# First projection weights cut by output channels, two tiles normalised in halves, and new orders of work for the first block on every engine

### Which function is being tuned?

```python
def reference(x, ...):
    h = layer_norm(x, ln_in_g, ln_in_b)                  # x: (1, 2048, 1024) float32
    mix = hybrid_mixer(h, ...)
    h = layer_norm(ALPHA * h + mix, ln1_g, ln1_b)
    return layer_norm(ALPHA * h + conv_gated_ffn(h, ...), ln2_g, ln2_b)

def hybrid_mixer(x, ...):
    z = x @ w_in + b_in                                  # 1024 -> 5 * 512
    q, k, v, xl, gl = jnp.split(z, [512, 1024, 1536, 2048], axis=-1)
    y_attn = chunk_band_attention(q, k, v, rel_table)
    xl = causal_dwconv(xl, lconv_w, lconv_b)             # width 4
    r = sigmoid(xl @ w_a + b_a); i = sigmoid(xl @ w_x + b_x)     # in 8 blocks of 64
    a = exp(-8 * r * softplus(-lam))
    h = scan(a, sqrt(1 - a * a) * (i * xl))              # h_t = a_t * h_(t-1) + u_t
    y = concatenate([y_attn, h * gelu(gl)], axis=-1)
    return y @ w_out + b_out
```

### Which lines change?

The weights of the first projection (jobs 0 to 3) are stored by groups of 128 output channels, each job one group with all 8 contraction tiles, where they were two contraction tiles with all 512 channels; so a product of the first block waits for one job and not for four. Tiles 0 and 1 are both normalised in two column halves, the first on ACT and the second on DVE, where ACT did tile 0 and DVE tile 1. POOL makes the low parts of jobs 0, 1 and 3, where it made that of job 3. The second tile of block 1 is loaded ahead of job 3. The lists of PE, ACT, DVE and POOL for units 0 to 3 are written out in a new order; from unit 4 on they are as before.

```diff
@@ -83,7 +83,7 @@
 HID = 4
 KEEP = 4
 
-POOL_JOBS = {3, JOB_V[1], JOB_V[3], JOB_OUT + 5, JOB_OUT + 7}
+POOL_JOBS = {0, 1, 3, JOB_V[1], JOB_V[3], JOB_OUT + 5, JOB_OUT + 7}
 
 
 GROUPS = []
@@ -210,8 +210,8 @@
 
     hT_hi = m.at(R_HT, "hT_hi", [KD, 896], F32R)
     hT_lo = m.at(R_HT + KD * 896 * 4, "hT_lo", [KD, 896], F32R)
-    wxl_hi = m.at(R_WXL, "wxl_hi", [KD, DA], F32R)
-    wxl_lo = m.at(R_WXL + 16384, "wxl_lo", [KD, DA], F32R)
+    wxl_hi = m.at(R_WXL, "wxl_hi", [NA, KD, P], F32R)
+    wxl_lo = m.at(R_WXL + 16384, "wxl_lo", [NA, KD, P], F32R)
     decay = m.at(R_LRU, "decay", [NA, 512])
     inflow = m.at(R_LRU + 8192, "inflow", [NA, 512])
     state = m.at(R_LRU + 16384, "state", [NA, 512])
@@ -327,7 +327,7 @@
 
         flat3 = lambda a: a.rearrange("p k n -> p (k n)")
         if j < JOB_GATES:
-            return flat3(wxl_hi[:, 2 * j:2 * j + 2, :]), flat3(wxl_lo[:, 2 * j:2 * j + 2, :])
+            return flat3(wxl_hi[:, j, :, :]), flat3(wxl_lo[:, j, :, :])
         if j == JOB_GATES:
             return (gw_hi[:, :, :, :].rearrange("p t g n -> p (t g n)"),
                     gw_lo[:, :, :, :].rearrange("p t g n -> p (t g n)"))
...
@@ -416,8 +416,6 @@
     def turn_blocks(s):
 
         b, c = divmod(s, NA)
-        if b == 0:
-            return [(1, k) for k in (range(0), range(0), range(0, 4), range(4, KD))[c]]
         return [(b + 1, 2 * c), (b + 1, 2 * c + 1)] if b + 1 < NBLK else []
 
     def turn_bank(i):
@@ -440,10 +438,9 @@
 
     def wait_norm(eng, n):
 
-        if n == 1:
-            eng.wait_ge(z1_ready, 1)
-        else:
-            eng.wait_ge(z_ready, n if n else 1)
+        eng.wait_ge(z_ready, n + 1)
+        if n < N0:
+            eng.wait_ge(z_low_ready, n + 1)
 
     def norm_tiles(s):
 
@@ -468,6 +465,7 @@
         t for s in range(UNITS) for t in norm_tiles(s)]
     assert sorted(NORM_ORDER) == list(range(TILES + 1))
     N0 = len(TILE_OF_BLOCK[0])
+    FIRST_NORMS = sum(len(TILE_OF_BLOCK[b]) for b in range(3))
 
     FRONT_JOBS = {8: 5}
 
@@ -512,10 +510,10 @@
             load_job(1)
             load_x(TILE_OF_BLOCK[1][0])
             load_job(2)
+            load_x(TILE_OF_BLOCK[1][1])
             load_job(3)
-            for t in TILE_OF_BLOCK[1][1:]:
-                load_x(t)
-            load_job(4)
+            load_x(TILE_OF_BLOCK[1][2])
+            load_job(JOB_GATES)
             for t in TILE_OF_BLOCK[2][:2]:
                 load_x(t)
             sp.wait_ge(turned, KD)
@@ -645,28 +643,36 @@
             pool.wait_ge(consts_in, 16)
             for n in range(N0):
                 norm_of(n)
-            done_norm = N0 + len(TILE_OF_BLOCK[1])
-            for j in sorted(POOL_JOBS)[:1]:
-                weights_lo(j)
-            norm_of(N0)
-            for k in range(KD):
-                h_low(0, k)
-            for n in range(N0 + 1, done_norm):
-                norm_of(n)
-            for s in range(UNITS):
+            weights_lo(0)
+            weights_lo(1)
+            xl_head(0)
+            norm_of(2)
+            weights_lo(3)
+            xl_head(1)
+            xc_low(0)
+            norm_of(3)
+            xl_head(2)
+            xc_low(1)
+            norm_of(4)
+            xl_head(3)
+            xc_low(2)
+            norm_of(5)
+            norm_of(6)
+            xc_low(3)
+            norm_of(7)
+            norm_of(8)
+            done_norm = FIRST_NORMS
+            for s in range(NA, UNITS):
                 for b, k in turn_blocks(s):
                     h_low(b, k)
                 xl_head(s)
-                if s < 2:
-                    xc_low(s)
                 for _ in norm_tiles(s):
                     norm_of(done_norm)
                     done_norm += 1
                 now = recur_units(s, 5)
                 for i in now[:1]:
                     input_u(i)
-                if not (s < 2):
-                    xc_low(s)
+                xc_low(s)
                 for i in now[1:]:
                     input_u(i)
 
@@ -863,7 +869,7 @@
 
                 t = NORM_ORDER[n]
                 r, i = rows(t), n % 3
-                a = z_slot(t)[0:r, :]
+                a = z_slot(t)[0:r, 0:D // 2 if n < N0 else D]
                 act.wait_ge(z_coef, n + 1)
                 nc.scalar.activation(a, a, ACT.Identity, scale=rstd[0:r, i, :], bias=z_shift[0:r, i, :]
                                      ).then_inc(z_ready, 1)
@@ -876,37 +882,49 @@
             nc.scalar.activation(soft[:, 1, :], soft[:, 0, :], ACT.Exp, scale=-1.0).then_inc(soft_act, 1)
             normalise(0)
             weights_hi(0)
+            normalise(1)
+            weights_hi(1)
             for k in range(KD):
                 h_high(0, k)
-                if k % 2 and k < KD - 1:
-                    weights_hi((k + 1) // 2)
-            done_norm = N0 + len(TILE_OF_BLOCK[1])
-            normalise(N0)
+            weights_hi(2)
+            act.wait_ge(rates_ready, 1)
+            xl_evacuate(0)
+            weights_hi(3)
+            normalise(2)
+            xl_evacuate(1)
             weights_hi(JOB_GATES)
-            act.wait_ge(rates_ready, 1)
-            for s in range(UNITS):
+            xl_evacuate(2)
+            normalise(3)
+            xl_evacuate(3)
+            normalise(4)
+            h_high(1, 0)
+            h_high(1, 1)
+            gates(0)
+            h_high(1, 2)
+            h_high(1, 3)
+            normalise(5)
+            gates(1)
+            normalise(6)
+            h_high(1, 4)
+            h_high(1, 5)
+            normalise(7)
+            h_high(1, 6)
+            h_high(1, 7)
+            normalise(8)
+            done_norm = FIRST_NORMS
+            for s in range(NA, UNITS):
                 for b, k in turn_blocks(s):
                     h_high(b, k)
-                if s == 3:
-                    for _ in norm_tiles(s - 1):
-                        normalise(done_norm)
-                        done_norm += 1
                 for n, i in enumerate(gate_units(s)):
                     if n:
                         for _ in norm_tiles(s - 1):
                             normalise(done_norm)
                             done_norm += 1
                     gates(i)
-                if s in (1, 2, 3):
-                    xl_evacuate(s)
-                for _ in norm_tiles(s - 1) if s and s != 3 and len(gate_units(s)) < 2 else ():
+                for _ in norm_tiles(s - 1) if s > NA and len(gate_units(s)) < 2 else ():
                     normalise(done_norm)
                     done_norm += 1
-                if s == 0 or s >= NA:
-                    xl_evacuate(s)
-                if s == 0:
-                    for n in range(N0 + 1, done_norm):
-                        normalise(n)
+                xl_evacuate(s)
                 if s >= 5 and (s - 5) % NA == 0:
                     root((s - 5) // NA)
                 if s in FRONT_JOBS:
@@ -1072,7 +1090,7 @@
                 slot = x_slot(t)
                 times = sum(x_slot(i) == slot for i in range(t + 1))
                 dve.wait_ge(x_in[slot], 16 * times)
-                if n >= 3 and n != 4:
+                if n >= 3:
                     wait_norm(dve, n - 3)
                 mean_and_var(z_slot(t)[0:rows(t), :], rows(t), n % 3, var_ready)
 
@@ -1168,14 +1186,12 @@
                 chain(v.tensor_tensor(out=a, in0=a, in1=e, op=ALU.mult))
                 chain(v.tensor_tensor(out=a2, in0=a, in1=a, op=ALU.mult))
                 chain(v.tensor_scalar(acc, a2, 1.0 / 17, None, ALU.mult))
-                for d in (15, 13, 11):
+                for d in (15, 13, 11, 9, 7, 5, 3):
                     chain(v.scalar_tensor_tensor(acc, acc, 1.0 / d, a2, ALU.add, ALU.mult))
 
             def rates():
 
-                a, a2, acc = soft[:, 2, :], soft[:, 3, :], rate[:, 0, :]
-                for d in (5, 3):
-                    chain(v.scalar_tensor_tensor(acc, acc, 1.0 / d, a2, ALU.add, ALU.mult))
+                a, acc = soft[:, 2, :], rate[:, 0, :]
                 chain(v.tensor_scalar(acc, acc, 1.0, None, ALU.add))
                 chain(v.tensor_tensor(out=acc, in0=acc, in1=a, op=ALU.mult))
                 chain(v.tensor_scalar(a, lam, -0.5, 0.0, ALU.mult, ALU.max))
@@ -1196,25 +1212,39 @@
             rates_start()
             for n in range(N0):
                 stats_of(n)
-            for d in (9, 7):
-                chain(v.scalar_tensor_tensor(rate[:, 0, :], rate[:, 0, :], 1.0 / d, soft[:, 3, :], ALU.add, ALU.mult))
-            z1 = z_slot(NORM_ORDER[1])
-            dve.wait_ge(z_coef, 2)
-            v.tensor_scalar(z1, z1, rstd[:, 1, :], z_shift[:, 1, :], ALU.mult, ALU.add).then_inc(z1_ready, 1)
-            done_norm = N0 + len(TILE_OF_BLOCK[1])
-            for j in range(4):
-                if j not in POOL_JOBS:
-                    weights_lo(j)
-                h_partial(0, 2 * j)
-                h_partial(0, 2 * j + 1)
-                if j == 1:
-                    stats_of(N0)
-            for n in range(N0 + 1, done_norm):
```

(84 more changed lines are left out.)

### What does the profiler show before the change?

How to read it: one execution, slowest core, us unless ns; L and a number is a source line. 1 busy time by engine, 2 the same in 40 slices (tenths; PEclk the granted TensorE clock), 3 DMA queues, 4 the chain that set the end, 5 groups by cost and what they waited for, 6 DMA issues and landing times.

```text
span 570.9 us, 8624 instructions; the slowest of 8 cores (562.7 to 570.9 us)
## 1 busy us (share of the span) xinstructions
PE 520.6 (91%) x3175; PEld 471.7 (83%) x3175; DVE 424.6 (74%) x689; ACT 318.7 (56%) x495; POOL 208.6 (37%) x316
## 2 busy tenths in 40 slices
PE   1777999996999999999799899699999999999994
PEld 1666987786878899888699888599999999999993
DVE  5787899988676779811677545669888888888866
ACT  3577989986485577312576530064656546546520
POOL 1342647759261801930564311002331232232212
PEclk9787999998999999999999889989999999999998
DMA  7823080000002345140031181255666555555401
GB/s 220 251 91 111 1 271 25 1 1 2 1 1 84 130 123 174 43 142 9 7 106 38 49 247 36 86 182 188 204 204 214 187 185 185 184 185 185 148 2 73
DMA packets 18656, 65.30 MB, mean 114 GB/s; under 512 B 2211, under 2 KB 2739, under 8 KB 18614
## 3 DMA queue, kind: packets, MB, share of 16 engines
q1 hardware_dynamic: 18614, 64.75, 35.2%
HBM read 63.69 MB, written 1.05 MB: 113 GB/s over the span
## 4 chain that ended last, share of the span: by engine, by line
PE 68%; DVE 11%; ACT 8%; issue 5%; POOL 4%; DMA 3%; DVEq 0%; SPq 0%; POOLq 0%; ACTq 0%
PE pair L197 19%; PE pair L198 19%; PE pair L199 19%; PE pair L1665 5%; DMA raw<-in_weights 2%; PE pair L1608 2%; POOL state L642 1%; PE pair L1618 1%; DVE pair L1099 1%; ACT hT_hi L811 1%; ACT z L868 1%; DMA z<-in_x 1%; ACT pair L832 1%; POOL xc_lo L633 1%; PE pair L1475 1%
## 5 line engine op out<-in xcount | busy, mean ns | idle before, releaser
L197 PE MATMUL pair<-h1T_hi,ffn_hi 128*128 128x258 f32 x352 | 100.9, 287 | 0.5 <-DVE h1T_lo L1361 0.5
L198 PE MATMUL pair<-h1T_lo,ffn_hi 128*128 128x258 f32 x352 | 100.4, 285 | 0.0
L199 PE MATMUL pair<-h1T_hi,ffn_lo 128*128 128x258 f32 x352 | 100.3, 285 | 0.0
L802 ACT ACTIVATE ffn_hi<-raw 128x1024 fp32r<-128x1024 f32 x66 | 69.6, 1058 | 50.8 <-PE pair L199 30.3
L775 POOL TENSOR_SCALAR up<-up,cols 128x2 f32<-128x2 f32 x44 | 46.8, 1065 | 136.8 <-ACT up L1019 136.8
L1048 DVE TENSOR_TENSOR ffn_lo<-raw,ffn_hi 128x1024 fp32r<-128x1024 f32 x66 | 80.4, 1221 | 13.5 <-ACT ffn_hi L802 13.5
L197 PEld LDWEIGHTS pair<-h1T_hi,ffn_hi 128*128 128x128 f32 x352 | 67.4, 192 | 1.4 <-DVE h1T_lo L1361 0.6
L198 PEld LDWEIGHTS pair<-h1T_lo,ffn_hi 128*128 128x128 f32 x352 | 67.7, 192 | 0.8
L199 PEld LDWEIGHTS pair<-h1T_hi,ffn_lo 128*128 128x128 f32 x352 | 67.4, 191 | 0.0
L197 PE MATMUL pair<-hT_hi,wxl_hi 128*128 128x384 f32 (+2 forms) x160 | 59.4, 371 | 6.1 <-DVE xc L1099 2.4
L198 PE MATMUL pair<-hT_lo,wxl_hi 128*128 128x384 f32 (+2 forms) x160 | 58.5, 366 | 0.0
(11 more groups left out here) (229 smaller groups left out, 1356.9 us busy)
## 6 DMA issues: line engine op xcount, KB each, us to landing
raw<-in_weights SPq DMA_DIRECT2D x95, 512.0 KB, 4.3
z<-in_x SPq DMA_DIRECT2D x16, 512.0 KB, 7.9
gain<-in_ln_g SPq DMA_DIRECT2D x2, 512.0 KB, 5.8
shift<-in_ln_b SPq DMA_DIRECT2D x2, 512.0 KB, 6.6
gain<-in_ln_in_g SPq DMA_DIRECT2D x1, 512.0 KB, 10.0
shift<-in_ln_in_b SPq DMA_DIRECT2D x1, 512.0 KB, 11.7
b_out<-in_b_out SPq DMA_DIRECT2D x1, 512.0 KB, 4.9
near_a<-in_near SPq DMA_DIRECT2D x1, 512.0 KB, 4.8
```

The costliest lines, as they stand in the source:

```text
L197: pe.matmul(out, w_hi, x_hi, start=start, stop=False)
L198: pe.matmul(out, w_hi, x_lo, start=False, stop=False)
L199: return pe.matmul(out, w_lo, x_hi, start=False, stop=stop)
L802: nc.scalar.activation(hi, raw[:, j % RAW_SLOTS, :], ACT.Copy, scale=weight_scale(j)).then_inc(w_hi_done, 1)
```

### How long did it take before?

| | |
|---|---|
| Time, median of 3 runs | 571.42 us (569.37 to 573.54) |
| The profiled execution's own time | 572.71 us |
| Span of its slowest core (core 4) | 570.9 us |
| Spans of the 8 cores | 562.7 to 570.9 us |
| PE busy | 520.6 us, 91% |
| DVE busy | 424.6 us, 74% |
| ACT busy | 318.7 us, 56% |
| POOL busy | 208.6 us, 37% |
| PE busy from 0 to 60 us | 36.7 us |
| DMA busy share, 20 to 30 us | 1.0 |

### What happened to the run time?

Run time went up by 2.4%.

| | before | after |
|---|---|---|
| Time, median | 571.04 us (569.37 to 573.54, 4 runs) | 584.78 us (584.14 to 585.57, 4 runs) |
| Ratio, 95% interval | | 1.0236 (1.0207 to 1.0265) |
| Spans of the 8 cores | 562.7 to 570.9 us | 578.8 to 582.3 us |
| PE busy over the span | 520.6 us | 520.1 us |
| Start of the transposes of block 2, slowest core | 49.24 us | 61.74 us |

The kernel became slower by 2.4%, in the direction that was forecast and by about twice the amount. PE does the same work; it waits longer for it.

The account below looks back on a forecast made before the run. PE, fully busy from 60 us, was taken to pass on any shift of unit 4's start: about 7 us later, about 0.8 given back, so 571.4 + 6.2 = 577.6 us, between 572.3 and 580.8.

Parts of the forecast that it names:

- the start of unit 4 decides: PE, fully busy from 60 us: any shift of block 2's first transposes, at 49.24 us before, passes on to the end.
- the serial order of the last three norms of block 2: Norms 6 to 8: three norms and two pairs of splits in series, 15.3 us; norm 8 ready about 56 us, not 49.2.
- when that chain begins: New lists before norm 6: unit 3's evacuation ends at about 33 us, DVE starts norm 6's statistics at about 41 us.
- What was to be given back behind the start: Stretch behind the start of block 2, where ACT and PE trade waits: about 0.8 us of the 7 us delay recovered.
- the early part: First block: products no longer wait for four jobs, DVE loses two low parts; unit 3's evacuation ends about 33 us, not 43.85.
- The strongest way to the other side: Early part, by dense full-clock matmuls and earlier tiles: norm 6 statistics at 34 us, block 2 turned at 49, time 571 us.

### Why the direction was right and the size half of what was measured

- **That the start of unit 4 decides.** The forecast took any shift of the first transposes of block 2, which stand ahead of the product of unit 4, to pass to the end. In the main this held: on core 0 they moved by 13.2 us and the span by 12.7, and over the eight cores the median start moved by 12.7 us and the median span by 14.65.
- **The main cause: the serial order of the last three norms of block 2.** The forecast said that high parts of block 1 wait for a scaling, low parts for the high parts, and that the statistics of the next norm stand behind the low parts in DVE's list, so that three norms and two pairs of splits follow each other in 15.3 us. Measured: statistics of norm 6 from 46.24 us, end of the scaling of norm 8 at 61.68, which is 15.4 us. The place of the statistics in DVE's list makes this chain: with the statistics of norms 6 to 8 moved up in that list and nothing else changed, block 2 is turned at 51.72 us in place of 61.74 and the kernel takes 575.54 us in place of 584.78. That is 9.2 of the 13.7 us that were lost. One small error stands in the sum: with scalings of 1.14 us the rows give 4.15 us for a norm and not 4.0, and 4.1 was measured (46.24 to 50.33).
- **The step that failed: when that chain begins.** The forecast walked the new lists and put the last evacuation of the first block at about 33 us and the statistics of norm 6 at about 41. On the slowest core they were at 37.8 and 46.2 us: this one term is 5.2 us short, and with it the sum, 6.2 us where the medians differ by 13.7. The walk from the evacuation to the statistics was right (8 us against 8.4), so the fault lies ahead of 33 us.
- **What was missed there: DVE instructions that POOL holds up.** The change gives POOL two low parts of weights, which it makes from 12.25 us on, and DVE's six small instructions on the decay rates of the recurrence come right then. On the slowest core two of them take 2.33 and 2.26 us with 4 elements per partition, and end within 0.1 us of POOL's instructions. In the kernel before, whose durations the forecast used, they take 0.16 to 0.17 us beside POOL's instructions on 128x1 (timelines of DVE and POOL in the kernel before):

```profile
27.23 0.17 DVE L1179 TENSOR_SCALAR rate<-rate 128x4 f32<-128x4 f32 x1
27.36 0.57 POOL L580 TENSOR_TENSOR rstd<-var_eps,minus_half 128x1 f32<-128x1 f32 x1
27.43 0.16 DVE L1180 TENSOR_TENSOR rate<-rate,softplus_tmp 128x4 f32<-128x4 f32 x1
```

With these six instructions put behind the low parts of block 0 and of weight job 2, and nothing else changed, the low parts of block 0 start at 14.33 us in place of 17.66, block 2 is turned 3.2 us earlier, and the kernel takes 582.17 us. On the median of the eight cores the statistics of norm 6 then start at 40.9 us in place of 45.3. The forecast had said about 41, so on the middle core what this stall cost, 4.4 us, is as large as the miss in that term.
- **What the slowest core adds: the lower clock.** The product of unit 3, the last of the first block, took 3.2 us on the three cores of the kernel after whose granted clock stayed at 1.00, and 4.4 to 4.7 us on the five where it fell to 0.50, the 1.2 GHz level. On the slowest core it began at 31.69 us, after PE had stood idle for 1.77 us, and its evacuation could start at 36.38:

```profile
31.69 0.39 PE L197 MATMUL pair<-hT_hi,wxl_hi 128*128 128x258 f32 x1 [1.77 <-DVE xc L1117]
...
36.38 0.26 ACT L828 ACTIVATE xl_bias<-pair,cols 128x1 f32<-128x1 f32 x1 [3.52 <-PE pair L199]
```

PE had stood idle for about as long on cores that kept the clock (1.75 us on core 4), so why it fell on some and not on others is open.
- **A second stall, whose price is not shown.** The cast of the first convolution result takes 2.04 us in the kernel after, beside POOL's low part of job 3, and 0.29 us in the kernel before. First POOL and DVE in the kernel after, then DVE in the kernel before:

```profile
26.26 2.39 POOL L594 TENSOR_TENSOR wxl_lo<-raw,wxl_hi 128x1024 fp32r<-128x1024 f32 x1
...
26.75 2.04 DVE L1131 CAST xc_hi<-xc 128x256 fp32r<-128x256 f32 x1
```

```profile
31.68 0.29 DVE L1113 CAST xc_hi<-xc 128x256 fp32r<-128x256 f32 x1
```

It holds up the next statistics and convolution by 1.75 us. It was not tried alone, and it was still there (2.05 us) with the rates moved, when the chain began at the forecast's 41 us.
- **What was to be given back behind the start.** The forecast took 0.8 us off. By the medians of the eight cores 1.9 us were added instead, so this term was 2.7 us wrong. Of the 1.9 us, 0.8 stand between the first two transposes of block 2 and the next two, 7.3 us before and 8.2 us after; the cause is open.
- **What the early part was worth.** With the new lists the last evacuation of the first block ended at 37.8 us where it had ended at 43.85. Products that wait for one job each and a DVE rid of two low parts are the likely reasons; they were not tried one by one. The gain was lost again in the chain, since norm 8 decides, and not that evacuation. With both edits together, the statistics moved up and the rate instructions moved later, block 2 is turned at 48.12 us and the kernel takes 570.08 us, as before (ratio 0.9986, 0.9960 to 1.0011). The storing of the weights by output channels is innocent: alone in the kernel before it gives 570.42 us (0.9973, 0.9942 to 1.0004).
- **The strongest way to the other side** was that the early part would end so soon that the statistics of norm 6 start at 34 us, block 2 is turned at 49 us, and the time stays at 571 us. In the kernel after they started at 46.2 us. With both edits they started at 34.42 us, block 2 was turned at 48.12 us, and the kernel took 570.08 us: the early part did not pay for more than a tie.

### What carries over to other kernels?

When lists of several engines are rewritten by hand, follow the last item each consumer needs (here norm 8) and not the first: an item with a long latency through other engines belongs in the list as soon as its input is there, never behind work that itself waits for the item ahead of it. Work given to POOL is not free for DVE: before it is moved, look at what DVE runs at that time, and put there what reads PSUM and one operand in SBUF, such as the splits, which kept their 0.40 us each here. And a duration from the old trace holds only beside the neighbours it had there.

### What did the runs show of the hardware?

- A DVE instruction of 4 elements per partition took 2.33 us (`TENSOR_SCALAR`) and 2.26 us (`TENSOR_TENSOR`) beside POOL's `TENSOR_TENSOR` of 128x1024, which takes 2.33 us (4.67 for two), and 0.16 us with POOL idle. The ends of the two fall within 0.1 us of POOL's two ends, as if each waited for a whole instruction of the other engine. Which two of the six instructions are hit differs from core to core with the moment at which POOL starts. The eight `SCALAR_TENSOR_TENSOR` that read one tensor from PSUM and one from SBUF took 0.40 us each beside the same POOL work, with the rates moved away, and 0.40 us without it. In the Trainium skill, SBUF — State Buffer, section "Who interferes with whom", the port pair that DVE and GpSimd share is an exclusive lock, taken by copies, casts and `tensor_scalar` in their two-port modes and, against GpSimd's reads, by instructions with two SBUF inputs, while those with at most one SBUF input stay clear outside such a mode. All three observations agree with it; which mode an instruction ran in is not seen in the profile.
- The traces fit a hold-up in the other direction too. In the kernel after, two low parts of the convolution result (`xc_lo`, 128x256) take 0.74 and 1.58 us on POOL; the second begins at 32.12 us, inside DVE's low part of the gate weights (31.88 to 33.10). With the rate instructions moved later it takes 1.57 us, again inside that DVE instruction. No run took the two apart.

The timeline of POOL in the kernel after, for these two, and DVE's instruction between them:

```profile
29.24 0.74 POOL L631 TENSOR_TENSOR xc_lo<-xc,xc_hi 128x256 fp32r<-128x256 f32 x1
...
31.88 1.22 DVE L1066 TENSOR_TENSOR gw_lo<-raw,gw_hi 128x1024 fp32r<-128x1024 f32 x1
...
32.12 1.58 POOL L631 TENSOR_TENSOR xc_lo<-xc,xc_hi 128x256 fp32r<-128x256 f32 x1
```
